# Four adaLN units moved from the token mixers to the two ends of the dense block

### What does this kernel compute?

```python
def trunk_layer(x, cvec, lp, layer, ctx):
    mod = (jax.nn.silu(cvec) @ lp['ada_w'] + lp['ada_b']).reshape(*cvec.shape[:-1], 1, 6, D_MODEL)
    sh1, sc1, g1, sh2, sc2, g2 = (mod[..., i, :] for i in range(6))
    y, new_ctx = mixer(rms_norm(x, lp['norm1_g']) * (1 + sc1) + sh1, lp, layer, ctx)
    x = x + g1 * y
    h = rms_norm(x, lp['norm2_g']) * (1 + sc2) + sh2
    if layer % 2 == 0:
        f = swiglu(h, lp['ffn_w1'], lp['ffn_w3'], lp['ffn_w2'])     # the dense block, width 2816
    else:
        f = moe_swiglu(...)                                         # 8 experts, top 2
    return x + g2 * f, new_ctx
```

### What was edited?

Units 10 and 11 of the first layer leave its mixers; their four tiles come behind `w_out` in the stream, ahead of the first tile of the dense block. Units 4 and 5 of the second layer leave its mixers; their four tiles come behind the last tile of the dense block. At both places TensorE multiplies them into the banks of X while it has no other product to do, ScalarE copies the rows to `adarow` and a second buffer `adarow_2` between the sums of the norm, and the turns are made later: within the first up products of the dense block, and behind the first fill of the second mixers. The broadcast of g2 of the first layer (`gate_rows(1)`) moves from before the second norm to the fifth down tile of the dense block. Fewer tiles of the next stage are split ahead of each end, and FILL is cut by four tiles for each layer.

```diff
--- before.py
+++ after.py
@@ -63,7 +63,7 @@
 N_OUT = 4
 
 
-ORDER = ('D C B c0 m4 c1 Q m5 K V *c d0 m6 d1 m7 b0 *d b1 m8 *b a0 m9 a1 m11 n2 n0 m10 n1 n3 *a', 'B C D c0 V K c1 Q *c m4 d0 m5 d1 b0 *d m6 b1 m7 *b a0 a1 m9 m10 m8 m11 *a')
+ORDER = ('D C B c0 m4 c1 Q m5 K V *c d0 m6 d1 m7 b0 *d b1 m8 *b a0 m9 a1 n2 n0 n1 n3 *a', 'B C D c0 V K c1 Q *c d0 d1 b0 *d m6 b1 m7 *b a0 a1 m9 m10 m8 m11 *a')
 
 
 def mixer_units(l):
@@ -94,6 +94,14 @@
 N_EXP = N_EXP_UP + N_EXP_DN
 
 
+EDGE = {("out", 0): [("ada", 0, 10), ("ada", 0, 11)], ("ffn", 0): [("ada", 1, 4), ("ada", 1, 5)]}
+
+
+def edge_units(where, l):
+
+    return EDGE.get((where, l), [])
+
+
 def stream_plan():
 
     first, number, t = {}, {}, 0
@@ -105,9 +113,15 @@
             t += N_BR[u[2]] if u[0] == "br" else 2
         first["out", l] = t
         t += N_OUT
+        for u in edge_units("out", l):
+            first[u] = t
+            t += 2
         first["ffn", l] = t
         if l == 0:
             t += N_FFN
+        for u in edge_units("ffn", l):
+            first[u] = t
+            t += 2
     return first, number
 
 
@@ -135,7 +149,7 @@
 for _u in sorted(NUMBER, key=NUMBER.get):
     if _u[0] == "ada":
         ADA_ROW[_u] = len(ADA_ROW) + 1
-WHOLE = {FIRST[_u] + _i for _u in ADA_ROW for _i in range(2)}
+WHOLE = {FIRST[_u] + _i for _u in FIRST if _u[0] == "ada" for _i in range(2)}
 SPLIT = [_t for _t in range(FIRST["ffn", 1]) if _t not in WHOLE]
 
 
@@ -214,12 +228,12 @@
     "c_op": (0, 0),
     "b_z0": (2, 1),
     "b_zT0": (1, 0),
-    "b_up0": (2, 1),
-    "b_T0": (0, 1),
+    "b_up0": (2, 0),
+    "b_T0": (0, 0),
     "b_sm0": (1, 1),
     "b_pT0": (1, 1),
-    "b_o0": (2, 1),
-    "b_z1": (1, 3),
+    "b_o0": (2, 0),
+    "b_z1": (1, 2),
     "b_zT1": (3, 1),
     "b_up1": (0, 1),
     "b_T1": (0, 0),
@@ -231,9 +245,9 @@
     "a_sm0": (2, 2),
     "a_wT0": (1, 0),
     "a_o0": (2, 1),
-    "a_n1": (7, 5),
-    "a_T1": (1, 0),
-    "a_sm1": (2, 2),
+    "a_n1": (5, 5),
+    "a_T1": (0, 0),
+    "a_sm1": (1, 2),
     "a_wT1": (0, 0),
     "a_o1": (2, 1),
 }
@@ -358,6 +372,7 @@
         kc_at = top[0]
         k_c = place("k_c", [P, 512])
         v_c = place("v_c", [P, 512])
+        adarow_2 = place("adarow_2", [P, 512], at=kc_at + 2048)
         top[0] = kc_at + 4608
         qk96 = place("qk96", [P, 12, BQK], at=kc_at)
         v_b = place("v_b", [P, 2, BH, BV])
@@ -455,7 +470,7 @@
 
             "sumsq rstd_ready xn_ready xn_T hf_ready hf1_ready hT_hi_ready hT_lo_ready half_set first_group_done "
 
-            "unit_out "
+            "unit_out edge_row edge_turn edge_out "
 
             "a_sq a_nst a_rstd a_qk a_roped a_T a_T_sb a_scores a_nmx a_exp a_w a_wT a_wT_sb a_o a_osq a_ost "
             "a_orstd a_on a_oT lam_p lam_e "
@@ -508,6 +523,8 @@
                 yield from unit_tiles(u)
             for i in range(N_OUT):
                 yield w_tile(T["w_out"][l], 2 * i, 2, 0, D)
+            for u in edge_units("out", l):
+                yield from unit_tiles(u)
 
         def load_rows(eng, l):
 
@@ -529,6 +546,8 @@
                         yield w_tile(T[w][0], nk * i, nk, c0, width)
             for i in range(N_FFN_DN):
                 yield w_tile(T["ffn_w2"][0], 2 * i, 2, 0, D)
+            for u in edge_units("ffn", 0):
+                yield from unit_tiles(u)
 
         def tile_view(buf, slot, ap):
             _, nk, width = ap.shape
@@ -873,6 +892,10 @@
                         act.wait_ge(S["hf_ready"], 2 * n + q // 2 + 1)
                     act.copy(quarter(hT_hi, q), hfT[:, q % 2, 4 * (q // 2):4 * (q // 2) + 4, :]).then_inc(
                         S["hT_hi_ready"], 1)
+                    if q == 1 and i == 2:
+                        split_to(t_ffn(0) + 2)
+                    elif q == 1 and i == 4:
+                        split_to(FIRST[first_in(1)] + 2)
 
             def ada_cols_out(u):
 
@@ -904,6 +927,23 @@
                         gc = GATE_CHUNKS[c][0] - CGATE
 
                         act.activation(gates[:, g, gc:gc + 512], bank, ACT.Tanh, scale=0.5).then_inc(S["unit_out"], 1)
+
+            edges = [0]
+
+            def edge_row(where, l, i):
+
+                for u in edge_units(where, l)[i:i + 1]:
+                    act.wait_ge(S["tile_used"], FIRST[u] + 2)
+                    act.copy((adarow, adarow_2)[i][:], X[:, 2 * i, :]).then_inc(S["edge_row"], 1)
+
+            def edge_out(where, l):
+
+                for i, u in enumerate(edge_units(where, l)):
+                    _, lu, c = u
+                    edges[0] += 1
+                    act.wait_ge(S["edge_turn"], edges[0])
+                    r = 32 * ((c // 2 == 5) * 2 + c % 2)
+                    act.copy(grow[r:r + G, lu, :], X[r:r + G, 2 + i, :]).then_inc(S["edge_out"], 1)
 
             full, rows = [None], [None]
 
@@ -969,6 +1009,8 @@
                 else:
                     for g in range(G):
                         norm_sums(4 * l + g)
+                        edge_row("ffn", l - 1, g)
+                    split_to(FIRST[first_in(l)] + 1)
 
                 norm_operand(4 * l)
 
@@ -986,6 +1028,8 @@
 
                 fill("c_in")
                 evac_pending()
+                if l:
+                    edge_out("ffn", l - 1)
 
                 act.wait_ge(S["unit_out"], n_out(("in", l, IN_C)))
                 for g in range(G):
@@ -1137,13 +1181,13 @@
                 split_to(t_out(l) + N_OUT)
                 for g in range(G):
                     gate_rows(0, g)
+                for g in range(G):
+                    norm_sums(4 * l + 2 + g)
+                    edge_row("out", l, g)
+                    if l == 1:
+                        gate_rows(1, g)
                 if l == 0:
-                    split_to(t_ffn(0) + HI - 1)
-                for g in range(G):
-                    norm_sums(4 * l + 2 + g)
-                    gate_rows(1, g)
-                if l == 0:
-                    split_to(t_ffn(0) + HI)
+                    split_to(t_ffn(0) + 1)
                 norm_operand(4 * l + 2)
 
 
@@ -1173,9 +1217,14 @@
                             act.activation(silu_s[:, g, 0:width], B[:, g, 0:width], ACT.Silu).then_inc(
                                 S["silu_ready"], 1)
                         split_to(w3_end + HI)
+                        if j == 0:
+                            edge_out("out", 0)
                     split_to(tf + N_FFN_UP + 1 + HI)
                     hid_hi(len(FCH), len(FCH) - 1, FCH[-1][1])
-                    split_to(tf + N_FFN + HI)
+                    split_to(tf + N_FFN_UP + 4 + HI)
+                    for g in range(G):
+                        gate_rows(1, g)
+                    split_to(tf + N_FFN)
                 else:
                     for g in range(G):
                         act.wait_ge(S["h_T"], g + 1)
@@ -1307,6 +1356,8 @@
                     split_to(8 + 1)
                 elif i == 2:
                     split_to(t_ffn(0) + 1)
+                elif i == 4:
+                    split_to(FIRST[first_in(1)] + 1)
                 operand_lo(0)
                 modulate(1)
                 for q in (1, 2, 3):
@@ -1631,7 +1682,7 @@
                                               ALU.mult).then_inc(S["hid_ready"], 1)
                     split_to(tf + N_FFN_UP + HI)
                     hid_lo(len(FCH) - 1)
-                    split_to(tf + N_FFN + HI - 1)
+                    split_to(tf + N_FFN)
                     residual(1)
                 else:
 
@@ -1836,6 +1887,30 @@
                                     start=first, stop=last)
                 tile_done(ins)
 
+            edges = [0]
+
+            def edge_products(where, l):
+
+                for i, u in enumerate(edge_units(where, l)):
+                    for half in range(2):
+                        t = FIRST[u] + half
+                        pe.wait_ge(RAW_IN[t % RAW], 16 * (t // RAW + 1))
+                        w = raw[:, t % RAW, :].rearrange("p (k n) -> p k n", n=512)
+                        for k in range(4):
+                            ins = pe.matmul(X[32 * k:32 * k + 32, 2 * i, :], sil32[:, 4 * half + k, :], w[:, k, :],
+                                            start=half == 0, stop=half == 1)
+                        tile_done(ins)
+                    edges[0] += 1
+                pe.wait_ge(S["edge_row"], edges[0])
+
+            def edge_turn(where, l):
+
+                for i, u in enumerate(edge_units(where, l)):
+                    c = u[2]
+                    r = 32 * ((c // 2 == 5) * 2 + c % 2)
+                    pe.matmul(X[r:r + G, 2 + i, :], tab[:, C_SEL:C_SEL + G], (adarow, adarow_2)[i][:], start=True,
+                              stop=True).then_inc(S["edge_turn"], 1)
+
             products, product_first = [0], [0]
             rows = [None, None]
 
@@ -1880,6 +1955,8 @@
                     run(prelude.take(4))
                     pe.wait_ge(S["cols_sb"], 2)
                 else:
+                    pe.wait_ge(S["gb_sb"], 4)
```

(16 more changed lines are left out.)

### What did one profiled run look like?

The page is one execution under the profiler, slowest core; times in us unless marked ns, Lnnn a source line. Parts: engine busy times, 40 slices in busy tenths (PEclk is TensorE's granted clock), DMA queues, the critical chain, the costliest instruction groups (busy, mean ns, idle before and its releaser), DMA issues.

```text
span 1897.4 us, 22144 instructions
## 1 busy us (share of the span) xinstructions
PE 1771.2 (93%) x8214; PEld 1393.7 (73%) x8214; DVE 1345.4 (71%) x1032; ACT 1099.9 (58%) x1026; POOL 224.4 (12%) x242
## 2 busy tenths in 40 slices
PE   5989997899989898788999999999999999999978
PEld 2867764678878666556878887887878888778856
DVE  1774555545457645554788888888888888888897
ACT  2535434544344344333777777777787777777754
POOL 2430112300004401001200000000000000000180
PEclk8999997999999999978999999999999999999999
DMA  9655677795546465632999999999999999999995
GB/s 329 221 201 203 215 262 243 228 334 191 178 125 205 151 222 200 222 115 101 356 364 366 382 361 380 370 365 384 361 377 373 365 386 357 378 370 368 381 332 198
DMA packets 234951, 546.43 MB, mean 288 GB/s; under 512 B 9668, under 2 KB 16312, under 8 KB 234896
## 3 DMA queue, kind: packets, MB, share of 16 engines
q1 hardware_dynamic: 227552, 523.09, 77.4%
q0 software_dynamic: 6992, 22.45, 3.5%
q10 hardware_dynamic: 352, 0.15, 0.0%
HBM read 537.10 MB, written 21.14 MB: 294 GB/s over the span
## 4 chain that ended last, share of the span: by engine, by line
PE 75%; DVE 9%; DMA 5%; ACT 5%; issue 4%; POOL 1%; SPq 0%; ACTq 0%; DVEq 0%
PE B L1771 19%; PE B L1773 18%; PE B L1772 18%; PE X L1771 4%; PE X L1773 4%; PE X L1772 4%; DVE lo L1251 3%; DVE conv L1410 2%; DMA raw<-in_moe_w 2%; ACT hi L830 2%; PE B L1835 2%; DMA raw<-in_ffn_w 1%; PE X L2184 1%; DMA raw<-in_w_in 1%; DMA raw<-in_ada_w 1%
## 5 line engine op out<-in xcount | busy, mean ns | idle before, releaser
L1251 DVE TENSOR_TENSOR lo<-raw,hi 128x2048 fp32r<-128x2048 f32 (+2 forms) x443 | 1015.4, 2307 | 225.2 <-ACT hi L830 221.1
L830 ACT CAST hi<-raw 128x2048 fp32r<-128x2048 f32 (+2 forms) x443 | 841.2, 1903 | 426.8 <-PE B L1773 304.5
L1771 PE MATMUL B<-hi,xg_hi 128*128 128x512 f32 x896 | 361.8, 404 | 16.1 <-DVE lo L1251 8.6
L1772 PE MATMUL B<-lo,xg_hi 128*128 128x512 f32 x896 | 350.9, 392 | 0.0
L1773 PE MATMUL B<-hi,xg_lo 128*128 128x512 f32 x896 | 350.8, 392 | 0.0
L1771 PE MATMUL B<-hi,hT_hi 128*128 128x512 f32 (+2 forms) x704 | 276.7, 393 | 16.3 <-DVE lo L1251 9.5
L1772 PE MATMUL B<-lo,hT_hi 128*128 128x512 f32 (+2 forms) x704 | 270.5, 384 | 0.0
L1773 PE MATMUL B<-hi,hT_lo 128*128 128x512 f32 (+2 forms) x704 | 270.3, 384 | 0.0
L1771 PEld LDWEIGHTS B<-hi,xg_hi 128*128 128x128 f32 x896 | 168.9, 188 | 71.8 <-DVE lo L1251 28.9
L1773 PEld LDWEIGHTS B<-hi,xg_lo 128*128 128x128 f32 x896 | 168.8, 188 | 36.9
L1772 PEld LDWEIGHTS B<-lo,xg_hi 128*128 128x128 f32 x896 | 169.3, 189 | 32.2
(11 more groups left out here) (330 smaller groups left out, 1578.0 us busy)
## 6 DMA issues: line engine op xcount, KB each, us to landing
raw<-in_moe_w SPq DMA_DIRECT2D x336, 1024.0 KB, 5.4
raw<-in_ada_w SPq DMA_DIRECT2D x48, 1024.0 KB, 6.0
raw<-in_w_in SPq DMA_DIRECT2D x48, 1024.0 KB, 5.1
raw<-in_ffn_w SPq DMA_DIRECT2D x33, 1024.0 KB, 5.1
raw<-in_w_out SPq DMA_DIRECT2D x8, 1024.0 KB, 4.9
xrows<-in_tables POOLq DMA_DIRECT2D x12, 512.0 KB, 11.2
yrows<-in_tables POOLq DMA_DIRECT2D x12, 512.0 KB, 28.6
raw<-in_a_w_o SPq DMA_DIRECT2D x4, 1024.0 KB, 12.4
```

Of the source, the lines that this page charges most:

```text
L830: act.copy(hi[:, h, 0:n], raw[:, s, 0:n]).then_inc(S["hi_ready"], 1)
L1251: dve.tensor_tensor(lo[:, s, 0:n], raw[:, s, 0:n], hi[:, h, 0:n].bitcast(F32), ALU.subtract).then_inc(S["lo_ready"], 1)
L1771: pe.matmul(out, s_hi, w_hi, start=start, stop=False)
L1772: pe.matmul(out, s_hi, w_lo, start=False, stop=False)
```

### What were the times without the change?

| | |
|---|---|
| median of three runs | 1895.06 us (1890.61 to 1899.73) |
| the profiled execution | 1899.18 us, span 1897.4 us |
| TensorE busy | 1771.2 us (93%) |
| VectorE busy | 1345.4 us (71%) |
| ScalarE busy | 1099.9 us (58%) |
| chain that ended last | PE 75%, DVE 9%, DMA 5%, ACT 5%, issue 4% |
| HBM | 537.10 MB read, 21.14 MB written |

### What did the forecast say?

TensorE was taken to bound the dense block and lead most of the chain in the mixers. Terms -8 - 2 + 2 + 2 + 3 = -3 us, stated as -5 us since mixers may give back more: 1890 us, range 1879 to 1902.

### What happened to the run time?

Change in run time: +0.57%.

The changed kernel takes 1903.64 us (median of 14 runs, 1898.86 to 1916.46), the kernel before 1893.83 us in the same sessions (14 runs): ratio 1.0057, 95% interval 1.0041 to 1.0073. It is slower by about 10.8 us (0.0057 x 1893.83; the medians differ by 9.8 us). The profiled execution took 1904.28 us, its span 1902.5 us.

A forecast was written before the change was run, and what follows sets the result against it.

The forecast's parts named there:

- The first mixers give back part of 8 us: Mixers: eight adaLN tiles taken out give back 5 us, plus an estimated 3 us for issue gaps, 8 us in all.
- The second mixers give back the rest of 8 us: Mixers: the same 8 us for eight tiles at 0.63 us each plus issue gaps, not divided between the layers.
- The ends come out at a higher clock, 2 us: Both dense block ends: moved products fit idle time and keep TensorE active, so its clock rises; 2 us gained for both.
- The moved gate broadcast, 2 us: Down products of the dense block: the second gate's broadcast, 1.94 us, moves to where TensorE is the limit; costs 2 us.
- The second end, 2 us: Second end of the dense block: fewer tiles split ahead, and one split by VectorE stands in the norm; costs 2 us.
- The transfers at the first end, 3 us: Behind the first end: adaLN tiles hold four ring buffers, dense tiles start later; 12 us of loads, counted as 3 us.
- The row products take the place of the broadcast before the first norm: Before the norm: row products replace the gate broadcast, so moving the broadcast to the down products costs 2 us.
- 2 us more that had been added in case they gave back more: Mixers: they may give back more, so the summed -3 us was stated as -5 us.
- The forecast's way to the slow side: All 12 us of loads stall TensorE in the full stretch, the mixers' 8 us half hidden: 1905 us; chance of slower 0.13.

The follow-up runs named there:

- the second half alone: Only units 4 and 5 of the second layer moved to the second end of the dense block, against the kernel before: 1893.81 us, ratio 0.9996.

### Why was the prediction wrong?

The main cause of the slowdown is the first half of the change, the move of units 10 and 11 of the first layer to the front of the dense block. Alone it took 1904.91 us against 1893.61 us, and the second half alone 1893.81 us. Within it the largest part, about 7 us, is contention of the dense tiles with 24 zero stores of 512 KB that GpSimd sends at the same place. With these stores sent one by one, one for each dense tile used, this half alone took 1895.56 us. Everything together was forecast as 5 us faster, 1890 us; it was about 10.8 us slower, 1903.64 us. The forecast failed in two steps above all: it took the time of the moved tiles in the mixers as won, and it priced the contention at 3 us.

Term by term, with the means of the stages over all profiles that share them (eight kernels were profiled: the kernel before and the changed one, each with the stores in one burst and spread; the first half of the change alone, likewise both ways; the second half alone; and the four units left out):

1. *The first mixers give back part of 8 us.* Wrong, and the first step that failed. They took 321.4 us with the units (three profiles) and 322.6 us without (five). About 1 us of this difference arises ahead of the place where tiles are missing and is scatter; from the first transposes of the last attention on it is 84.4 us with the units and 84.6 without. The forecast priced an adaLN tile by the mean share of all 48 such tiles on the chain. These four stood in the last attention. In the kernel before the chain of 236 to 321 us has some 11 us of adaLN products (13.4% of it), in the changed kernel 5.7 us (6.7%), and it is no shorter: steps of ScalarE, VectorE and GpSimd that had run beside the tiles take their place on it. So the tiles filled waits. From its first transposes to the twelve of the second group, a stretch that has two tiles less, it is 37.6 us without them and 37.8 with them. Without them TensorE was idle more and its granted clock was lower: in 236 to 303 us it was 0.85 in the changed kernel, 0.92 before (rows in this order; 0.85 to 0.87 in all five profiles without the units, 0.90 to 0.95 in all three with them):

```profile
236.00:303.00 67.00, 52.90 (x295) 37.67 (x295) 33.73 (x48) 24.93 (x58) 6.23 (x8) 0.85 0.59 204
```

```profile
236.00:303.00 67.00, 55.82 (x333) 35.27 (x332) 36.72 (x50) 27.40 (x62) 8.27 (x11) 0.92 0.78 273
```

   In all three profiles with the units the sixteen products with the values took 2.05 us; in all five without them 3.5 to 3.8 us. These products are on the chain. That is up to 1.7 us, and the twelve transposes ahead of them (1.53 us with, 2.3 to 2.8 us without) bring about one more; it is work at the 1.2 GHz level in place of the 2.4 GHz one. The sixteen products of the scores between them do not sort this way: 1.95, 1.95 and 2.79 us with the units, 2.02 us in three profiles and 3.65 and 3.81 us in two without. The Trainium skill, page "TensorE: Matmul & The Clock Gate", section "What's actually happening", says that the array's clock is set to one of these two levels by how busy TensorE has been of late. The trace agrees: the same products took 3.80 us behind the idler stretch, with the units left out, and 2.07 us behind the busier one, in the kernel before. That nothing comes back is shown; that the clock has a part in it beside the filled waits is only read from these eight profiles, as no run held the clock up with the units gone.

2. *The second mixers give back the rest of 8 us.* They gave 5.5 us (238.6 us in four profiles with the units gone from there, 244.1 us in four with them; 4.0 us if the one profile at 248.6 us, 6 us above the three others, is left aside). With all four units left out and nothing in their place, the kernel was 5.9 us faster (0.9969, interval 0.9956 to 0.9983, that is 3.2 to 8.3 us). That is about all that the move could have won. Both mixers together gave 4.3 us in the means of the stages, against the 8 us of the forecast.

3. *The ends come out at a higher clock, 2 us.* The clock did rise, from 0.90 to 1.00 and from 0.86 to 1.00. It bought next to nothing. At the second end the transposes of the norm shrank from 2.82 to 1.53 us and the wait for the operand behind them grew from 0.41 to 2.67 us. The stage from these transposes to the pooling products took 36.9 us with the units there whether its granted clock was 1.00 (second half alone) or 0.95 (changed kernel). At the first end the first up product started 17.8 us behind the gate broadcast instead of 18.2. Here VectorE and ScalarE lead, and a faster TensorE only waits sooner.

4. *The moved gate broadcast, 2 us.* Right. The rest of the dense block took 120.7 us with it (four profiles) and 118.7 us without (four).

5. *The second end, 2 us.* It cost 5.0 us (37.0 against 31.9 us). The forecast counted one split in the norm. It left out that fewer tiles were split ahead, so that the fills behind the norm waited for splits as well (2.70 us in the profile of the second half alone, 1.15 us in the changed kernel), the 1.03 us of the two turns, and the wait of 0.97 us ahead of the pooling products. These 5 us take back about all that the second mixers gave.

6. *The transfers at the first end, 3 us.* The mechanism was right and the size wrong: about 7.4 us. With the stores in one burst TensorE took 30.4 us from the transposes of the first hidden chunk to those of the second when the units stood there (33.2 and 27.7 us in two profiles) and 24.6 us without them (three profiles), and from the second chunk to the third 24.3 us and 22.7 us. With the stores spread both stretches took 22.7 us in all three profiles, with the units there or not. So the 5.8 + 1.6 = 7.4 us are contention. The first part holds the waits for tiles: TensorE stood idle there for 8.4 and 4.6 us, against 0.8 to 2.5 us without the units. The second part is work behind these waits at a granted clock of 0.93 instead of 1.00. The times of whole kernels say the same with wide intervals: by the medians the changed kernel gains 6.5 us by the spread, the first half alone 9.4 us and the kernel before 2.3 us, which leaves 4.2 and 7.1 us for the contention that the units bring; by the means of the runs it is 7.0 us both times, give or take about 4 us by resampling the runs.

   The ring explains it. In the kernel before six dense tiles were issued by 352.6 us and had landed at 357.6 us, when the stores began (357.4 us). In the changed kernel only two were issued until 354.4 us; four of the six buffers held adaLN tiles until TensorE had used them, and four dense tiles were issued between 355.4 and 358.0 us, just ahead of the stores (359.0 us). They landed at 362.3, 366.8, 374.2 and 384.2 us, with the stores spread all by 370.8 us. The DMA engines are full from there on (share 1.03), and the kernel before already had no tile to spare at the end of the burst, for TensorE stood 2.5 us idle there. Of the 12 us of loads that the forecast reckoned for these four tiles, about 7.4 us came out as time. The forecast had reckoned that most of the load would land ahead of the full stretch; one of the four tiles did. The Trainium skill, page "DMA: Bandwidth & Descriptors", section "Queues, rings and completion order", says that each DMA engine takes turns between the queues that have work, packet by packet. The trace agrees in kind: a 1 MB tile on SyncE's queue, 5.2 us to landing at the median of the dense block, took 32.91 us to landing on the chain while the stores of GpSimd's queue were under way.

7. *The row products take the place of the broadcast before the first norm.* Their further cost was left without a price. It is about 1.0 us. The first up product started no later with them (17.8 us behind the gate broadcast, 18.2 us without the units): TensorE waits 3.07 us for its operand instead of 2.02 us, because the transposes ahead ran faster. From it to the transposes of the first hidden chunk it is 30.3 us instead of 28.9, of which the two turns are 1.03 us. In the changed kernel one wait for a split, 1.45 us, stands there as well, in none of the three other profiles with the units:

```profile
364.48 0.47 PE L1822 MATMUL B<-hi,hT_hi 128*128 128x512 f32 x1 [3.07 <-DVE hT_lo L1347]
371.65 0.50 PE L1822 MATMUL B<-hi,hT_hi 128*128 128x512 f32 x1 [1.45 <-DVE lo L1300]
377.32 1.03 PE L1911 MATMUL X<-adarow,tab 128*2 128x512 f32 x4
```

   With the stores spread the stage from the gate broadcast to the third chunk is 2.6 us longer with the units than without (95.05 against 92.4 us), but 1.6 us of that lie in the last products of `w_out`, ahead of the norm: they ended 9.3 us behind the start of the broadcast instead of 7.7, at a granted clock of 0.81 instead of 1.00 in these 9 us. Up to there the same kernels with the burst run the same instructions, and no store has been sent yet, so this is scatter between executions.

The terms add up to 1.2 + 7.4 + 1.0 + 2.0 + 5.0 - 5.5 = 11.1 us, against 10.8 us measured; with scatter of 1 us and more in several of them, so close a sum is partly luck. From the forecast of -5 us it is 16.1 us: 4.4 us by the contention, 3.7 us by the mixers and 2 us more that had been added in case they gave back more, 3 us by the second end, 2 us by the clock, and 1 us by the work at the first end. The forecast's way to the slow side, loads that fall into the full stretch and mixers that give back half, at 1905 us, is in kind what happened. That its number fits is partly luck: it had all 12 us of loads as stalls where 7.4 us came, and the second end at 2 us where it cost 5. It was held to be unlikely, though the profile showed the two things that made it likely: a stretch with the DMA share at 1.02 whose wait for a tile was already on the chain, and an attention chain in which TensorE led only some of the steps.

What stays open: how large the contention is in a given execution. The third chunk turned 12.1 us late in the profile of the changed kernel and 6.2 us late with the first half alone; there is one profile of each.

### What carries over to other kernels?

Before work is moved out of a stage, look at what TensorE did in that very place: a filler between the steps of another engine's chain gives nothing back, while its copy elsewhere costs something. Before tiles are put ahead of others in a ring, look at what the transfers do when the ring is to be filled again: four buffers taken ahead of a burst of stores cost about 7 of the 12 us that their loads take. And before a stage is priced from one pair of profiles, look at how far the unchanged stages of the two differ; here the second mixers differed by 11.4 us in the pair and by 5.5 us in the means.

### What did the runs show of the hardware?

In an attention whose steps on other engines take as long as the tiles that TensorE fills in beside them, the granted clock of TensorE went with a few fillers. With four tiles of work of about 1 us each in the last attention the x16 products with the values took 2.05 us in three profiles of three; without them they took 3.5 to 3.8 us in five of five. The stretch with less work on TensorE was no shorter (84.6 us against 84.4).

While 24 stores of 512 KB ran in one burst, 1 MB tiles took up to 25.1 us from issue to landing in the kernel before and up to 32.9 us in the changed one. With one store sent for each tile they took 5.1 us at the median in both, at most 7.8 and 12.5 us.

A wait cost more than itself: behind waits for tiles of 8.4 us (changed kernel) and 4.6 us (first half alone) the same 22.7 us of dense products took 24.3 us, at a granted clock of 0.93 instead of 1.00.
